# Projection k steps beside the block inverse and the scan, issued in pairs

**Profiler page.** How to read it: one execution, slowest core, us unless ns; L and a number is a source line. 1 busy time by engine, 2 the same in 40 slices (tenths; PEclk the granted TensorE clock), 3 DMA queues, 4 the chain that set the end, 5 groups by cost and what they waited for, 6 DMA issues and landing times.

```text
span 1640.1 us, 22146 instructions
## 1 busy us (share of the span) xinstructions
PE 1534.6 (94%) x7769; PEld 1231.6 (75%) x7769; DVE 924.5 (56%) x1538; ACT 652.0 (40%) x1371; POOL 585.0 (36%) x496
## 2 busy tenths in 40 slices
PE   4999999999999999998987998999999999899997
PEld 3877876787777877787765886788787786688885
DVE  5355256542565335645342459776676659944557
ACT  4343245522445234453441435233332343345444
POOL 1005133341324322252330026666665429831001
PEclk7999999999999999999677998999999999999999
DMA  5111001200102011011104333444444696333533
GB/s 186 39 58 34 14 21 32 66 26 14 52 7 59 27 27 39 14 52 52 40 1 165 117 103 96 142 141 148 143 152 143 215 375 209 85 97 98 196 97 140
DMA packets 135043, 152.75 MB, mean 93 GB/s; under 512 B 9436, under 2 KB 89612, under 8 KB 134936
## 3 DMA queue, kind: packets, MB, share of 16 engines
q1 hardware_dynamic: 134936, 151.32, 28.6%
HBM read 109.31 MB, written 41.99 MB: 92 GB/s over the span
## 4 chain that ended last, share of the span: by engine, by line
PE 67%; DVE 13%; POOL 6%; issue 6%; DMA 5%; ACT 2%; SPq 0%; DVEq 0%; POOLq 0%; ACTq 0%
PE ps L2085 7%; PE ps L2028 6%; PE ps L2029 6%; PE ps L2030 6%; PE ps L2333 4%; PE ps L2335 4%; PE ps L2334 4%; PE ps L2187 4%; PE ps L2320 3%; PE ps L2321 3%; PE ps L2322 3%; DVE db_lo L1755 3%; DVE da_lo L1753 3%; DMA w_bot<-in_w_up_dram 3%; PE ps L2273 2%
## 5 line engine op out<-in xcount | busy, mean ns | idle before, releaser
L2028 PE MATMUL ps<-big_hi,w_hi 128*128 128x512 f32 x464 | 213.8, 461 | 0.0
L2333 PE MATMUL ps<-db_hi,da_hi 128*128 128x512 f32 x448 | 177.6, 396 | 11.3 <-DVE db_lo L1755 11.3
L2029 PE MATMUL ps<-big_lo,w_hi 128*128 128x512 f32 x464 | 186.2, 401 | 0.0
L2030 PE MATMUL ps<-big_hi,w_lo 128*128 128x512 f32 x464 | 184.9, 399 | 0.0
L2334 PE MATMUL ps<-db_lo,da_hi 128*128 128x512 f32 x448 | 174.5, 390 | 0.0
L2335 PE MATMUL ps<-db_hi,da_lo 128*128 128x512 f32 x448 | 174.5, 390 | 0.0
L1753 DVE TENSOR_TENSOR da_lo<-a_raw,da_hi 128x512 fp32r<-128x512 f32 x112 | 103.4, 923 | 101.0 <-ACT da_hi L1302 100.9
L1302 ACT ACTIVATE da_hi<-a_raw 128x512 fp32r<-128x512 f32 x112 | 70.7, 631 | 173.8 <-PE ps L2335 151.1
L2320 PE MATMUL ps<-bt_hi,ring_hi 128*128 128x512 f32 x320 | 127.5, 398 | 4.3 <-DVE ring_lo L1675 3.6
L2322 PE MATMUL ps<-bt_hi,ring_lo 128*128 128x512 f32 x320 | 128.1, 400 | 0.0
L2321 PE MATMUL ps<-bt_lo,ring_hi 128*128 128x512 f32 x320 | 127.7, 399 | 0.0
(11 more groups left out here) (283 smaller groups left out, 3473.0 us busy)
## 6 DMA issues: line engine op xcount, KB each, us to landing
a_raw<-act_dram SPq DMA_DIRECT2D x112, 256.0 KB, 2.6
act_dram<-s_act SPq DMA_DIRECT2D x64, 256.0 KB, 2.0
wd<-in_w_down_dram SPq DMA_DIRECT2D x15, 1024.0 KB, 7.1
w_raw<-in_w_in_dram SPq DMA_DIRECT2D x28, 512.0 KB, 3.9
act_dram<-c SPq DMA_DIRECT2D x48, 256.0 KB, 5.0
w_raw<-in_w_up_dram SPq DMA_DIRECT2D x18, 512.0 KB, 4.5
w_bot<-in_w_up_dram SPq DMA_DIRECT2D x16, 512.0 KB, 5.7
x_in<-in_x_dram SPq DMA_DIRECT2D x8, 512.0 KB, 6.5
```

Of the source, the lines that this page charges most:

```text
L2028: nc.tensor.matmul(acc, w_hi[s][:, k, :], rhs_hi, start=(k == 0), stop=False)
L2029: nc.tensor.matmul(acc, w_hi[s][:, k, :], rhs_lo, start=False, stop=False)
L2030: last = nc.tensor.matmul(acc, w_lo[s][:, k, :], rhs_hi, start=False, stop=(k == KT - 1))
L2333: nc.tensor.matmul(acc, da_hi[s][:, cols], db_hi[s][:, :], start=start, stop=False, skip_group_check=True)
```

**Old kernel.**

| what | value |
| --- | --- |
| time, median of three runs | 1646.76 us |
| profiled execution: time / span | 1642.12 / 1640.1 us |
| TensorE busy (PE) | 1534.6 us, 94% of the span |
| VectorE / ScalarE / GpSimd busy | 56% / 40% / 36% |
| granted TensorE clock, mean | 0.961 |
| chain that ended last: TensorE's share | 67% |
| block inverse of head 1, 318 to 400 us | TensorE busy 77.37 of 82 us |
| scan of head 1, 400 to 512 us | TensorE busy 107.08 of 112 us |
| scan of the last head, 767 to 860 us | TensorE busy 83.85 of 93 us, clock 0.72 |

**Reference program.**

```python
h = rms_norm(x, pre_mix_norm)
proj = h @ w_in                       # one projection for all heads
fox_o = forgetting_attention(fq, fk, fv, log_f)          # 8 heads x 64
gdn_o = gated_delta_chunked(cq, ck, cv, g, beta)         # 4 heads x 128, chunks of 64
...
# inside gated_delta_chunked
t_inv = triangular_solve(eye + m, eye, lower=True, unit_diagonal=True)   # the block inverse
def step(state, inp):                                                    # the scan
    v_new = uc - einsum(wc, state)
    o = einsum(qd, state) + einsum(ac, v_new)
    state = state * gl + einsum(kd, v_new)
...
x = x + rms_norm(concat(fox_o, gdn_o) @ w_out, post_mix_norm)
x = x + rms_norm(square(relu(rms_norm(x, pre_mlp_norm) @ w_up)) @ w_down, post_mlp_norm)
```

**Patch.** In the block inverse the schedule counts the k steps that it would have issued after a fill (`owed`) and issues them after the fill at which two have come together. In the scan, the six k steps of two chunks, which had a place each (three places in a chunk), stand at three places, two at each: the first and the last place of an even chunk and the middle place of an odd one. The number and the order of the k steps stay as they were.

```diff
+SCAN_PAIRS = {(0, 0): 0, (0, 2): 2, (1, 1): 4}
...
-    n, pause = 0, 0
+    n, pause, owed = 0, 0, 0
     for fill in fills:
         out.append(fill)
...
         if n == 2:
             parts(KT)
         elif n > 2:
-            if step == OWN_STEPS and pause < 5:
+            if step + owed == OWN_STEPS and pause < 5:
                 pause += 1
                 continue
             left = len([f for f in fills if f[0] not in ("gl", "decay")]) - n + 1
-            parts(1 if step < OWN_STEPS else max(1, (steps - step) // left))
+            owed += 1 if step + owed < OWN_STEPS else max(1, (steps - step - owed) // left)
+            if owed >= 2:
+                parts(owed)
+                owed = 0
     parts(steps - step)
     return out + due
...
                 def beside_scan(i, n):
 
-                    if with_gemm and i < NCHUNK:
-                        unit_index, k = divmod(SCAN_STEP_PARTS * i + n, KT)
-                        part(SCAN_UNITS[unit_index], j + 1, k)
+                    if with_gemm and i < NCHUNK and (i % 2, n) in SCAN_PAIRS:
+                        first = 2 * SCAN_STEP_PARTS * (i // 2) + SCAN_PAIRS[(i % 2, n)]
+                        for p in (first, first + 1):
+                            unit_index, k = divmod(p, KT)
+                            part(SCAN_UNITS[unit_index], j + 1, k)
```

**Effect.** The kernel now needs 0.53% more time.

With the change the kernel takes 1652.22 us (median of 15 runs), against 1644.74 us before (median of 15 runs). The ratio, estimated from all runs of both, is 1.0053, with a 95% interval of 1.0035 to 1.0072: slower by 5.8 to 11.8 us, about 8.7 us (the two medians alone differ by 7.5 us). The profiled execution after took 1647.73 us, with a span of 1645.8 us.

The account below looks back on a forecast made before the run. The prediction took TensorE, nearly always busy in the three heads with projection, to bound the kernel. Its terms, -12 + 1 + 3.5 + 1, gave about -6.5 us: 1640 us, range 1631 to 1650 us.

Parts of the forecast that it names:

- The gain of 12 us, 147 steps that save 0.08 us each: Block inverse (75 steps) and scan (72): a pair's second k step skips the 0.08 us entry behind small float32 matmuls.
- The waits for transposed probabilities, 1 us: Scan, even chunks that lose their middle step: some 1 us of new TensorE waits before products with transposed probabilities.
- The v_new waits, 3.5 us in odd chunks: Scan, 24 odd chunks losing the step before the product that needs v_new: about 0.15 us of wait each, 3.5 us.
- The block inverse, 1 us of new waits: Block inverse: lone steps also filled waits, but most results are used two fills later, so about 1 us is lost.
- The strongest way to slower, 1654 us: Scan: convolutions delay v_new in most odd chunks and TensorE's clock falls, 24 x 0.8 us against 12; slower overall 0.12.

**Why the prediction was wrong.**

The forecast was 1640 us, some 6.5 us faster; measured were 8.7 us slower (1.0035 to 1.0072).

**The main cause of the slowdown.** The change takes the k step (three 512-column matmuls of the next head's projection) out of the middle of each even chunk of the scan. That step lay over a chain of two VectorE instructions, the state update and then the copy of the transposed probabilities, ahead of the products that use them. Without it TensorE waits in chunks 2, 4, 10 and 12 of three scans: 7.4 us in twelve waits for these copies, where there were none before. With all scan pairs alone the kernel lost 5.1 us (2.0 to 8.4); with nothing changed but this middle step, moved to the front of the chunk, it lost 3.8 us (1.0 to 6.6); with two pairs per two chunks, but a single step kept in the middle of even chunks and one at their end, no loss was measured (ratio 0.9999, 0.9975 to 1.0023). With a step kept in the middle but a pair at the end of even chunks the kernel still lost 4.9 us (0.3 to 9.7), with a longer wait for v_new and a fallen clock in place of the twelve waits. The pairs of the block inverse cost 3.3 us alone, with an interval that includes zero (-1.0 to 7.6).

**The gain of 12 us, 147 steps that save 0.08 us each: the step that failed.** The prediction took the gap from the first to the second start of a step, 0.32 us against 0.24 us within the step, for a cost of changing from small float32 matmuls, and multiplied it by the count of merged steps in the block inverse (75) and in the scan (72). It did not look at the gap ahead of the first start. In the block inverse, between fills (groups of four small float32 products or transposes), 0.89 us pass from one fill to the next and 0.81 us from a fill to a step: what the second gap has more, the first has less. Two fills with two steps took 3.19 us singly and 3.18 us with the steps in a pair, and in the whole block inverse of head 0 TensorE's busy time fell by 0.18 us for 21 merged steps, so of these 6.0 us next to nothing came. In the scan two chunks without any wait went from 13.14 to 12.97 us with three merged steps, and the busy time of head 2's scan fell by 1.02 us with 24, at the full clock: 0.04 to 0.06 us a step, so about 3 us of the 5.8 us in three scans (an estimate from head 2). The recorded busy time of the first matmuls fell by 11.9 us, from 213.8 to 201.9 us; most of it was never on the clock.

**The waits for transposed probabilities, 1 us: mis-sized.** The place was right, even chunks that lose their middle step, but the size was 7.4 us, and the prediction gave no working for its 1 us. The copy stands behind the state update in VectorE's order, and that waits for a product on TensorE itself (kd times v_new), which starts 1.2 us before the copy ends (613.36 to 614.56). The time did not grow by all of the new waits, since the merged steps of the scan saved time against them: in head 2's scan idle time grew by 2.29 us and the scan by 1.27 us. Three times this is 3.8 us, within the 2.0 to 8.4 us measured for the scan pairs alone.

**The v_new waits, 3.5 us in odd chunks: too large.** In odd chunks TensorE came to wait for v_new in chunk 7 alone, 0.5 us in each of three scans; over all chunks these waits went from 3.3 to 3.9 us. In chunk 9 of head 1, which the estimate was made from, the wait did not come: v_new began 0.49 us after the state product instead of 1.19 us, as the convolution ahead of it on VectorE ended earlier against TensorE.

**The block inverse, 1 us of new waits.** Its direction holds in the trace: with the pairs of the block inverse alone, the wait ahead of the transposes that make kbT grew in head 0 from 1.7 to 2.4 us, since they lost the one step ahead of them, and head 0's inverse took 88.20 us instead of 87.77 us, both at the full clock. Pairs that come one fill later cut this wait to 0.97 us, and lengthened the one ahead of the transposes of kn by 0.7 us and opened one of 0.8 us for qnT, an operand of the next products. Whether these waits make up all of the 3.3 us stays open, as that figure is not clear of its uncertainty.

**The strongest way to slower, 1654 us.** That its time was near is luck; its mechanism was not this one: it named v_new in odd chunks and a falling clock. The mean granted clock over 15 runs after was 0.963, against 0.964 in 35 runs of the kernel before, so the clock has no large part in the 8.7 us.

**What to carry to other kernels.**

A gap between two starts is a cost only if the gap ahead of it is not shorter by as much: measure over a whole period, from one instruction to its next like (fill to fill), before multiplying a difference by a count, and do so in each surrounding that the count covers; here the same merging saved next to nothing between the fills and about 0.05 us a step in the scan. Work that is put beside a chain of dependences on an in-order engine is also what hides that chain; before moving it, ask at its old place what the next instruction waits for, and follow that through the other engine's program order back to the last product it depends on. Where such work can be grouped, keep one piece at each place with a short chain behind it, and group only what is left.

**What the runs showed that was not expected.**

One wait may cost more than its length. When the middle step was put back and the second pair kept, TensorE waited 1.48 us for v_new in chunk 12 instead of 0.90 us, and in all three scans the granted clock fell right behind it from full speed to half (2.4 to 1.2 GHz) for some 6.8 us. Here are TensorE's windows around the wait in head 0 of that kernel (wait from 272.6 to 274.1 us):

```profile
270.00:272.00 2.00, 2.00 (x12) 1.54 (x12) 2.00 (x2) 1.13 (x6) 2.00 (x1) 1.00 0.00 0
272.00:274.00 2.00, 0.60 (x5) 0.35 (x3) 1.97 (x7) 0.00 (x0) 1.82 (x2) 1.00 0.00 0
274.00:276.00 2.00, 1.92 (x8) 1.09 (x8) 1.86 (x8) 0.97 (x3) 1.92 (x3) 0.89 0.00 0
276.00:278.00 2.00, 2.00 (x9) 2.00 (x10) 0.04 (x1) 0.84 (x3) 0.95 (x3) 0.50 0.00 0
```

A k step's matmuls then stand 0.43 us apart instead of 0.24 us. In the profile of the kernel before, with a wait of 0.90 us, the clock stayed up in this chunk in all three scans. But the shorter wait does not rule the fall out: with pairs in the block inverse only, whose scan is the same as before, the clock fell in this chunk of head 1 too, behind a wait of 0.90 us (0.50 from 476.00 to 482.80 us). So the runs show the fall more often behind the longer wait, and no bound between the two. The kernel with the longer wait lost 4.9 us in 12 runs at a mean clock of 0.960, though its twelve waits for transposed probabilities were gone. That the fall is what cost these 4.9 us fits its profile, one execution, but was not tested by itself.
